# Moving 24 weight subtractions per layer from VectorE to GpSimd in a two-layer hybrid decoder trunk

**Trace summary.** The page is one execution under the profiler, slowest core; times in us unless marked ns, Lnnn a source line. Parts: engine busy times, 40 slices in busy tenths (PEclk is TensorE's granted clock), DMA queues, the critical chain, the costliest instruction groups (busy, mean ns, idle before and its releaser), DMA issues.

```text
span 1812.8 us, 30564 instructions
## 1 busy us (share of the span) xinstructions
PE 1692.6 (93%) x13028; PEld 1567.7 (86%) x13028; DVE 1143.9 (63%) x1430; ACT 773.6 (43%) x998; POOL 345.3 (19%) x229
## 2 busy tenths in 40 slices
PE   6999989999989998999999999898899999989996
PEld 6899879878988897999989898897798898979996
DVE  4586679955455676644576756898644466674445
ACT  3454433733224354444455445247222434444442
POOL 1124430001200032310151336000021002241102
PEclk9999999999999999999999999999999999999998
DMA  6755635422234644666666565453312355356663
GB/s 192 186 180 175 198 113 144 138 84 71 71 106 130 200 135 117 187 187 185 208 176 188 170 186 171 121 151 106 94 59 87 89 186 163 117 163 186 184 186 119
DMA packets 380606, 267.65 MB, mean 148 GB/s; under 512 B 21084, under 2 KB 361400, under 8 KB 380472
## 3 DMA queue, kind: packets, MB, share of 16 engines
q1 hardware_dynamic: 377624, 255.22, 47.7%
q10 hardware_dynamic: 2848, 10.49, 1.7%
HBM read 264.62 MB, written 1.05 MB: 147 GB/s over the span
## 4 chain that ended last, share of the span: by engine, by line
PE 75%; DVE 16%; ACT 3%; issue 3%; POOL 2%; DMA 1%; SPq 0%; DVEq 0%; POOLq 0%; ACTq 0%
PE bank L696 14%; PE bank L698 13%; PE bank L697 13%; PE bank L709 6%; PE banks4to L698 5%; PE banks4to L697 5%; PE banks4to L696 5%; DVE ring_lo L1623 4%; PE banks4to L1048 2%; PE banks4to L1057 2%; PE banks4to L1029 2%; ACT ring_hi L1229 1%; DVE small L1642 1%; DVE x_tok L1637 1%; ACT work L1229 1%
## 5 line engine op out<-in xcount | busy, mean ns | idle before, releaser
L1623 DVE TENSOR_TENSOR ring_lo<-ring_raw,ring_hi 128x1024 fp32r<-128x1024 f32 x438 | 591.2, 1355 | 400.7 <-ACT ring_hi L1229 387.7
L1229 ACT ACTIVATE ring_hi<-ring_raw 128x1024 fp32r<-128x1024 f32 x444 | 467.8, 1057 | 508.9 <-PE bank L698 312.8
L696 PE MATMUL bank<-xT_hi,ring_hi 128*128 128x256 f32 x2224 | 641.5, 288 | 22.5 <-POOL ring_lo L2198 9.0
L697 PE MATMUL bank<-xT_lo,ring_hi 128*128 128x256 f32 x2224 | 633.3, 285 | 0.0
L698 PE MATMUL bank<-xT_hi,ring_lo 128*128 128x256 f32 x2224 | 633.1, 285 | 0.0
L696 PEld LDWEIGHTS bank<-xT_hi,ring_hi 128*128 128x128 f32 x2224 | 430.7, 194 | 33.1 <-issue 18.4
L697 PEld LDWEIGHTS bank<-xT_lo,ring_hi 128*128 128x128 f32 x2224 | 430.9, 194 | 1.7
L698 PEld LDWEIGHTS bank<-xT_hi,ring_lo 128*128 128x128 f32 x2224 | 430.5, 194 | 0.0
L2204 POOL TENSOR_TENSOR hT_lo<-work,hT_hi 128x512 fp32r<-128x512 f32 x44 | 78.6, 1788 | 511.9 <-ACT hT_hi L1229 511.6
L698 PE MATMUL banks4to<-ring_hi,hT_lo 128*128 128x512 f32 x352 | 140.6, 399 | 0.0
L697 PE MATMUL banks4to<-ring_lo,hT_hi 128*128 128x512 f32 x352 | 140.1, 398 | 0.0
(11 more groups left out here) (304 smaller groups left out, 2424.8 us busy)
## 6 DMA issues: line engine op xcount, KB each, us to landing
ring_raw<-in_w_in_dram SPq DMA_DIRECT2D x100, 512.0 KB, 3.9
ring_raw<-in_ffn_wg_dram SPq DMA_DIRECT2D x88, 512.0 KB, 3.9
ring_raw<-in_ffn_wu_dram SPq DMA_DIRECT2D x88, 512.0 KB, 3.9
ring_raw<-in_ffn_wd_dram SPq DMA_DIRECT2D x88, 512.0 KB, 3.4
ring_raw<-in_xa_wkv_dram SPq DMA_DIRECT2D x32, 512.0 KB, 3.7
ring_raw<-in_s_glu_w_dram SPq DMA_DIRECT2D x16, 512.0 KB, 3.5
ring_raw<-in_mix_w_out_dram SPq DMA_DIRECT2D x16, 512.0 KB, 3.4
ring_raw<-in_xa_wq_dram SPq DMA_DIRECT2D x16, 512.0 KB, 4.0
```

What stands on the lines that cost most here:

```text
L696: mm(o, a[0], b[0], start=first, stop=False, **kw)
L697: mm(o, a[0], b[1], start=False, stop=False, **kw)
L1229: return nc.scalar.activation(o, i, func, **kw)
L1623: st.mark(tt(lo_flat(n), raw_flat(n), hi_flat(i), ALU.subtract), s_lo["dve"])
```

**Timings so far.**

- time, median of 3 runs: 1814.32 us (1809.41 to 1814.63)
- time of the profiled execution: 1814.63 us
- its span, granted TensorE clock: 1812.8 us, 0.977
- TensorE matmul busy: 1692.6 us, 93%
- VectorE busy: 1143.9 us, 63%
- ScalarE busy: 773.6 us, 43%
- GpSimd busy: 345.3 us, 19%
- the chain that ended last: PE 75%, DVE 16%, ACT 3%, POOL 2%

**Computes.**

```python
z = x @ w_in                                   # D -> 6400 columns
u, z_lru, z_rw, z_gate = split(z)              # the last 3 * 1024 columns are the gates
merged = sum(sigmoid(g_b) * y_b for g_b, y_b in zip(split(z_gate, 3), (y_s5, y_lru, y_rw)))
f = merged @ mix_w_out
x = layer_norm(ALPHA * x + f)
```

**Change tried.** All 24 gate pieces of each layer join the list of pieces whose subtraction GpSimd does. The 24 calls disappear from VectorE's program, and GpSimd's program gets them: eight ahead of the two memsets, two behind them, and the rest between and behind the rounds of the `W_bd` loop. Order of pieces, ring sizes, loads and arithmetic stay as they are.

```diff
--- before.py
+++ after.py
@@ -146,7 +146,7 @@
 PIECES = [(kind, j, m) for kind, j in PLAN if kind not in NOT_WEIGHTS for m in range(2)]
 INDEX = {x: n for n, x in enumerate(PIECES)}
 PLAIN = ("w1", "w2", "lru", "rw")
-POOL_LO = [("g0", 0, 0), ("g1", 0, 0), ("z", 0, 0)]
+POOL_LO = [("gate", j, m) for j in range(12) for m in range(2)] + [("g0", 0, 0), ("g1", 0, 0), ("z", 0, 0)]
 SPLIT_AT = {}
 LO_AT = {}
 for _n, _x in enumerate(PIECES * L):
@@ -1880,31 +1880,23 @@
                 convolve(1)
                 lo_to("z", ZORD[12])
                 convolve(2)
-                lo_to("gate", 0, 0, further=False)
                 convolve(3)
-                lo_to("gate", 0, further=False)
                 s5_skip(NW - 1)
 
                 for t in range(NW):
                     ins = ts(kk[:, t, :], zrw[:, 4 + t, 1:T + 1], pc("k_k", t), None, ALU.mult)
                 st.then(ins, s_kk)
-                lo_to("gate", 1, 0, further=False)
                 shift(0, 4)
-                lo_to("gate", 1, further=False)
                 shift(8, 4)
-                lo_to("gate", 2, 0, further=False)
                 dve.wait_ge(*at(s_nrm, 1))
                 st.then(v.reciprocal(kk_norm, kk_norm))
-                lo_to("gate", 2, further=False)
                 st.then(tt(kk, kk, kk_norm, ALU.mult))
-                lo_to("gate", 3, 0, further=False)
 
                 dve.wait_ge(*at(s_lga, 12))
                 a_, th_, gi_, h_ = wk[4], wk[5], wk[3], wk[6]
                 st.then(tt(h_, a_, a_, ALU.mult))
                 st.then(stt(th_, h_, 1.0, th_, ALU.add, ALU.mult), s_lq)
                 st.then(tt(gi_, gi_, xc, ALU.mult))
-                lo_to("gate", 3, further=False)
                 dve.wait_ge(*at(s_lm, 1))
                 st.then(tt(gi_, gi_, th_, ALU.mult))
                 for t in range(NW):
@@ -1987,10 +1979,8 @@
                     for par in range(2):
                         st.mark(tt(G4[:, 4 * g:4 * g + 4, par, :], bank(4 + 2 * (g % 2) + par, 4, P),
                                    const("maskG").unsqueeze(1).to_broadcast([P, 4, P]), ALU.mult), s_Ge)
-                lo_to("gate", 4, 0, further=False)
                 merge(2)
                 merge(3)
-                lo_to("gate", 4, further=False)
 
                 dve.wait_ge(*at(s_N, 1))
                 dve.wait_ge(*at(s_p3, 7))
@@ -2017,11 +2007,8 @@
                     st.then(ins, s_Td)
 
                 turned(M_bd, 1)
-                lo_to("gate", 5, 0, further=False)
                 turned(X_bd, 2)
                 for i in range(5):
-                    if i < 3:
-                        lo_to("gate", 5 + i, further=False)
                     for b in range(2):
                         dve.wait_ge(*at(s_WY, 2 * i + b + 1))
                         m = const(f"off{2 << i}").unsqueeze(1).to_broadcast([P, 8, C])
@@ -2032,10 +2019,7 @@
                     dve.wait_ge(*at(s_Wp, 2 * (i + 2)))
                     st.then(tt(Wst, Wst, tmpB, ALU.add), s_Wst)
                     turned(X_bd, i + 3)
-                    if i < 2:
-                        lo_to("gate", 6 + i, 0, further=False)
                     if i == 4:
-                        lo_to("gate", 8, 0, further=False)
                         for k in range(4, 8):
                             merge(k)
 
@@ -2044,7 +2028,6 @@
                     for par in range(2):
                         r = slice(C * par, C * par + C)
                         st.mark(v.tensor_copy(Usb[r], bank(4 + par, 2, NW, C)[r, 0]), s_Ue)
-                    lo_to("gate", 8 + c, further=False)
                     if c < NC - 1:
                         dve.wait_ge(*at(s_Sn, c + 1))
                         pcb = pC[:, :, c:c + 1].to_broadcast([P, NW, C])
@@ -2054,7 +2037,6 @@
                             st.then(tt(new, new, pcb, ALU.mult), s_S)
                         else:
                             st.then(tt(new, src, pcb, ALU.mult), s_S)
-                        lo_to("gate", 9 + c, 0, further=False)
 
                 lo_to("k", 0)
                 dve.wait_ge(*at(s_mean, 1))
@@ -2189,6 +2171,9 @@
                 for t in range(NT):
                     st.then(tt(xtok[:, t, :], xtok[:, t, :], lnbc[:, 0, :], ALU.mult), s_xg)
                     st.then(tt(xtok[:, t, :], xtok[:, t, :], lnbc[:, 1, :], ALU.add), s_xg)
+
+            def gate_lo(j, m):
+                piece_lo("gate", j, m)
 
             def piece_lo(kind, j, m, l=None):
 
@@ -2261,10 +2246,18 @@
                 st.then(g.memset(zrw[:, :, 0:1], 0.0), s_zz)
                 st.then(g.memset(lx[:, :, 0:3], 0.0), s_zz)
 
+                for j in range(4):
+                    for m in range(2):
+                        gate_lo(j, m)
+
                 pool.wait_ge(*at(s_ops, 1))
                 st.then(g.memset(W_bd[0:C, :, C:P], 0.0))
                 st.then(g.memset(W_bd[C:P, :, 0:C], 0.0), s_p3)
+                gate_lo(4, 0)
+                gate_lo(4, 1)
                 for i in range(6):
+                    if i == 5:
+                        gate_lo(8, 0)
                     r = slice(C, P)
                     for b in range(2):
                         sl = slice(8 * b, 8 * b + 8)
@@ -2275,6 +2268,13 @@
                         else:
                             pool.wait_ge(*at(s_tmp, 2 * (i - 1) + b + 1))
                             st.then(tt(W_bd[r, sl, C:P], Wst[r, sl], tmpB[r, sl], ALU.add), s_Wp)
+                    if i < 3:
+                        gate_lo(5 + i, 0)
+                        gate_lo(5 + i, 1)
+                gate_lo(8, 1)
+                for j in range(9, 12):
+                    gate_lo(j, 0)
+                    gate_lo(j, 1)
                 ln(1)
                 ln(2, ("g1", 0, 0))
                 for j in range(NF // 2):
```

**Effect.** Run time went up by 1.0%.

The changed kernel takes 1831.52 us (median of 4 runs, 1830.48 to 1832.57) against 1814.47 us: ratio 1.010 (95% interval 1.0082 to 1.0119), about 17 us slower. The profiled execution took 1830.46 us, span 1828.7 us. The executions of the kernel before fall into two groups, at 1809 to 1810 us (mean granted clock 0.982 to 0.985) and at 1814 to 1816 us (0.974 to 0.977, the profiled one among them), so the ratios are not the quotients of the medians, and a difference of a few us is read from the intervals and from the traces.

What follows compares the result with a forecast made beforehand. The prediction took TensorE, 93% busy, to bound the kernel almost everywhere. Its terms gave 2.4 - 0.5 - 1.0 = 0.9 us a layer, 1.8 us for two: 1814.3 becomes 1812.5 us, range 1804 to 1822.

Steps and rivals of the forecast that it cites:

- contention read as shared bandwidth: Doubling loop: beside a GpSimd gate piece, VectorE's Wst addition takes about 1.4 us longer in two rounds a layer.
- what of it reaches TensorE: Doubling loop: of each longer Wst addition an estimated 0.5 us reaches TensorE, in two rounds: -1.0 us a layer.
- The first stage: Chain through the scan, VectorE dense: one moved subtraction saves 1.23 us but costs 1.74, so -0.5 us a layer.
- The gains: TensorE's waits for the masks (line 2004) and merges (line 1974) each shrink about 1.2 us: 2.4 a layer.
- The other side: About four pieces a layer reach TensorE about 1 us late, gains fail: 11 us lost, 1825 us; slower 0.22.

**Why the prediction was wrong.**

The prediction said 1812.5 us (1804 to 1822), no change that matters. Measured were 1831.5 us, 17 us slower than before. It had seen that the engines disturb each other, and where; what it did with that was wrong.

**The main cause.** In the doubling loop GpSimd's gate subtraction of 2.36 us starts just before VectorE's Wst addition, which reads two SBUF operands. The addition then takes 3.42 us instead of 1.23, in six rounds of the two layers. TensorE waits for it directly in four of them, and those four became 17.5 us longer in total. The rest nearly cancels: the first stages added 6.4 us, and other stretches gave 7.9 back. Two runs show that this overlap is the cause. With the same subtractions on the same engine, but started after the addition, the addition took 1.23 us, the rounds 14.8 us, and the kernel 1817.1 us. With all subtractions back on VectorE and only a useless GpSimd operation of 2.32 us at that place, the addition took 3.38 us, the same four rounds became 15.8 us longer, and the kernel took 1830.3 us.

**The step that failed: contention read as shared bandwidth.** Ahead of the change, three VectorE subtractions had taken 7.86 us beside GpSimd's work on x_tok. The prediction made an average of it, 2.62 us each, and priced the addition at 1.4 us more. The three were not alike: the first took 1.21 us, the others 3.39 and 3.41. The trace of the kernel before gives the same for all of VectorE's subtractions from 480 to 700 us (least, median and most, in ns):

```profile
L1623 DVE TENSOR_TENSOR ring_lo<-ring_raw,ring_hi x46: 1212/1225/3439, 503.7 to 696.4; 128x1024 fp32r<-128x1024 f32 x46
```

The engines don't share, they take turns by whole instructions. The addition's length is that of GpSimd's operation plus 1.06 us: 3.42 = 2.36 + 1.06 in the changed kernel, 2.95 = 1.89 + 1.06 and 3.38 = 2.32 + 1.06 with the two scratch operations. The average hid this. What a short operation pays is set by what is left of the other engine's operation, not by its own length: a 256-wide one went from 0.41 to 2.37 us. The Trainium skill, page "SBUF — State Buffer", section "SBUF: two separate sides", states that rule: the port pair that VectorE and GpSimd share is an exclusive lock, held for the whole instruction, which a VectorE operation with two SBUF inputs needs too. The trace agrees, by the three sums above.

**The step that failed next: what of it reaches TensorE.** Of 1.4 us the prediction let 0.5 us a round through, in two rounds a layer, 2 us in all. Of the real 2.2 us, TensorE waited 1.5 us in each of the four rounds.

**The step that was missing: the clock.** After three of the four waits TensorE's granted clock fell from 1.00 to 0.50 (2.4 to 1.2 GHz) for some microseconds. The round of the changed kernel in which it stayed up was 1.6 us longer than before; two in which it fell were 4.8 and 4.7, and the last 6.3 us longer. So about 6 of the 17.5 us are waiting and about 11 are the slow clock. With a useless GpSimd operation of 1.89 us in place of the subtraction TensorE waited 1.0 instead of 1.5 us a round, the clock fell in one of four rounds, and the rounds grew by 7.7 us in total; with one of 2.32 us it fell in three and they grew by 15.8. The prediction had no term for it. These counts are of one execution of each kernel.

**The first stage: mis-sized.** Predicted was a loss of 0.5 us a layer, seen were about 3. The prediction priced one subtraction there. All eight fall into a dense VectorE chain, where 0.5 us operations took 2.5 us and a 1.22 us one 3.31. TensorE's wait for the chain through the scan grew from 4.4 to 6.8 us, and one of 1.7 us ahead of it was new. With only these eight moved the kernel took 1816.4 us, 0.26% more than before (interval 0.12 to 0.40%). Where the rest of the change was in place and the loop's overlap gone, the same eight cost 7.9 us by the medians (1817.1 against 1809.2).

**The gains: one right, one not.** Each was forecast at about 1.2 us. TensorE's wait for the masks of the triangular system fell from 1.6 to 0.5 us, as forecast. The wait for the merges fell from 1.8 to 0.7 us, but the wait just ahead of it grew by 0.8 us, since a piece had again met an addition. With the pieces kept clear of the additions that loss was gone, but the subtraction ran into a merge with two SBUF operands (1.96 instead of 0.69 us) and the wait was 1.9 us. That kernel, with the first stage back on VectorE, took 1809.2 us, 0.17% less than before (0.06 to 0.29%). Relief of VectorE was worth no more than this here, and part of it is the clock: behind the shorter wait for the masks it stayed at 1.00, and the stretch from there to the loop's first additions took 13.7 instead of 15.2 us in each layer. Its ten executions took 1808.0 to 1810.5 us, and so did 10 of the 26 of the kernel before; its gain is that none took longer.

**The other side, as the prediction put it** (pieces late for TensorE, 1825 us), named the right direction and the wrong mechanism: in the loop pieces that started later still made the kernel 14 us faster.

The kernel with the pieces started after the addition stayed above the kernel before (1817.1 against 1814.4 us). What is left there is the first stage: with only its eight subtractions taken back to VectorE, the time was 1809.2 us. What stays open is why these eight cost 7.9 us there and only 2.0 us, by the medians, when they alone were moved. The clock fell at different places in these kernels, and the runs do not show what decides where.

**What to carry to other kernels.**

Before you move SBUF work to GpSimd, look at what VectorE does at the same time: each of its operations with two SBUF operands that starts meanwhile can wait for the end of GpSimd's whole instruction, however short it is itself. Relief counted in VectorE's busy time says little: here 59 us of work were taken off it, and 44 us came back, nearly all as waiting inside other operations. Let GpSimd wait for the critical operation to end, and price a new TensorE wait with the clock that may fall behind it.

**What the runs showed of the hardware that was not expected.**

- VectorE and GpSimd exclude each other by whole instructions when VectorE reads two operands from SBUF (1.23 to 3.42 us), and also for a one-tensor `TENSOR_SCALAR` from SBUF (0.41 to 2.37 us). GpSimd waits too: the second subtraction of a pair took 3.21 us instead of 2.36 when the addition had come between.
- A VectorE operation with an operand in PSUM isn't held up: 0.69 us for the merge's first half while GpSimd was busy, and 1.29 us for two copies from PSUM with and without.
- A wait of 1.0 us in TensorE's stream was followed by the lower clock in one of four rounds, a wait of 1.5 us in three of four, in both kernels that had it. The lower clock cost 3.1 to 4.7 us each time, two to three times the wait itself. Each kernel was traced once, so these are counts of four rounds and not rates.
